# One softmax map per 64 partitions in the differential heads of a streaming-encoder layer

### Which function is being tuned?

```python
def differential_attention(q, k, v, lam, subln_w, lambda_init):    # 4 heads, 2 maps, 64 dims; v is 128 wide
    s = jnp.einsum('bqhtd,bkhtd->bhtqk', qi, k).astype(jnp.float32) * scale
    p = jax.nn.softmax(jnp.where(allowed, s, NEG_INF), axis=-1)
    a = p[:, :, 0] - lam * p[:, :, 1]
    return jnp.einsum('bhqk,bkhe->bqhe', a.astype(v.dtype), v)
    ...
    out = rmsnorm(out, subln_w, SUBLN_EPS) * (1.0 - lambda_init)

def reference(x, norm_w, w_in, sinks, lambda_q1, ..., w_o, final_norm_w):
    h = rmsnorm(x, norm_w[l], NORM_EPS)
    q_a, k_a, v_a, g_a, q_b, k_b, v_b, g_b = jnp.split(h @ w_in[l], SPLITS, axis=-1)
    ...   # rotary positions on q_a, k_a, q_b, k_b; lam from four vectors and lambda_init
    out_a = sliding_window_sink_attention(q_a, k_a, v_a, sinks[l]) * jax.nn.silu(g_a)
    out_b = differential_attention(q_b, k_b, v_b, lam, subln_w[l], lambda_init) * jax.nn.silu(g_b)
    x = x + jnp.concatenate([out_a, out_b], axis=-1) @ w_o[l]
    return rmsnorm(x, final_norm_w, NORM_EPS)
```

### Which lines change?

Scores now come map by map: each map of a head takes its own 1,024 columns of PSUM, all 128 own frames on partitions, with the map's 64 dimensions as the rows of the product. The queries are turned with the factor -SCALE, so the greatest score is a minimum, which VectorE finds in one pass per map that also adds the mask. ScalarE takes the exponentials per map. VectorE joins the maps in SBUF (map 0 plus weight times map 1, unnormalized), and eight plain transposes turn the joined map; the 1/sum of map 0 moves into the head's normalization and gate. The second map always sits in banks 2 and 3, the first in 0 and 1 or 4 and 5 by turns. All low halves are VectorE's. The heads' steps are interleaved anew, three input pieces land in the rotary buffers, which are idle until then, the ring of split pieces has eight slots for seven, and lambda's three steps lie in three places of the plan.

```diff
+        plan += {1: [("lamdot",)], 2: [("lamexp",)], 3: [("lambda",)]}.get(n, [])
...
-    plan += [("scores", 0), ("max", 0), ("rope", ("qa", 0)), ("exp", 0), ("own", "ga", 2, 4), ("norm", 0),
-             ("gate", "ga"), ("scores", 1), ("max", 1), ("sum", ("qa", 0)), ("window", 0),
-             ("weights", 0)]
-    splits(("gb", 0))
-    plan += [("exp", 1), ("weighed", 0), ("parted", 0), ("norm", 1), ("window", 1)]
-    splits(("gb", 1), ("gb", 2), ("gb", 3))
-    plan += [("weights", 1), ("weighed", 1)]
...
+    plan += [("scores", 0), ("max", 0), ("own", "ga", 1, 4), ("rope", ("qa", 0)), ("exp", 0), ("norm", 0), ("gate", "ga"),
+             ("scores", 1), ("weights", 0), ("max", 1), ("window", 0), ("exp", 1),
+             ("weighed", 0), ("parted", 0), ("norm", 1), ("sum", ("qa", 0))]
+    splits(("gb", 0), ("gb", 1))
+    plan += [("window", 1), ("scores", 2), ("weights", 1), ("wzero",), ("rope", ("ka", 0)), ("rope", ("ka", 1)), ("max", 2), ("exp", 2),
+             ("weighed", 1), ("parted", 1), ("sum", ("ka", 0)), ("sum", ("ka", 1)), ("norm", 2), ("own", "gb", 0, 2),
+             ("turn", ("ka", 0)), ("turn", ("ka", 1)), ("turned", ("ka", 0)), ("turned", ("ka", 1))]
+    splits(("gb", 2), ("gb", 3))
+    plan += [("scores", 3), ("weights", 2), ("max", 3), ("exp", 3), ("turn", ("qa", 0)), ("weighed", 2), ("parted", 2),
+             ("turned", ("qa", 0)), ("norm", 3), ("own", "gb", 2, 4)]
     splits(("h", 0))
+    plan += [("weights", 3), ("gate", "gb"), ("weighed", 3), ("parted", 3), ("wscores",), ("wsoftmax",)]
+    splits(("h", 1), ("vb", 0), ("h", 2))
...
+IN_ROPE = [("x", 5), ("x", 6), ("x", 7)]
-BEHIND = len(EARLY_PIECES) + EARLY_SLOTS
+BEHIND = len(EARLY_PIECES) + EARLY_SLOTS + len(IN_ROPE)
-PARTED_BY_DVE = (2, 3)
+PARTED_BY_DVE = (0, 1, 2, 3)
-FIRST_SLOTS, ALL_SLOTS = 6, 7
+FIRST_SLOTS, ALL_SLOTS = 6, 8
...
+            if piece in IN_ROPE:
+                return (rope_raw, rope_cos, rope_sin)[IN_ROPE.index(piece)][:].rearrange("p r c -> p (r c)")
...
-        def score_banks(h):
-            return ps[:, 3 * (h % 2):3 * (h % 2) + 2, :].rearrange("p b c -> p (b c)"), ps[:, 3 * (h % 2) + 2, :]
+        def score_banks(h, m):
+            first = 2 if m == 1 else 4 * (h % 2)
+            return ps[:, first:first + 2, :].rearrange("p b c -> p (b c)")
...
+                    if h >= 1:
+                        pe.wait_ge(exp_ok, 2 * h)
-                    for level, dst in ((B, sb), (A, sa)):
-                        for c in range(0, KEYS_OF[level], HALF):
-                            for n, (a, b) in enumerate(TERMS):
-                                mm = pe.matmul(dst[:, c:c + HALF], qbd[:, a, h, level, :], kT[:, b, h, c:c + HALF],
+                    for c in range(0, S, HALF):
+                        for n, (a, b) in enumerate(TERMS):
+                            for m in range(2):
+                                rows = slice(m * HD, (m + 1) * HD)
+                                mm = pe.matmul(score_banks(h, m)[:, c:c + HALF], q_b[rows, a, h, :], kT[rows, b, h, c:c + HALF],
...
-                    for level, dst, first in ((B, sb, 0), (A, sa, S)):
-                        for t in range(KEYS_OF[level] // P):
-                            mm = pe.matmul(dst[:, t * HD:(t + 1) * HD], prob[:, h % 2, first + t * P:first + (t + 1) * P],
-                                           comb[:, h % 2, level, :], start=True, stop=True)
+                    for t in range(NS):
+                        keys_t = slice(t * P, (t + 1) * P)
+                        tr = pe.transpose(score_banks(h, 0)[:, keys_t], prob[:, h % 2, 0, keys_t], ident[:])
...
+                    for m in range(2):
+                        act.wait_ge(max_ok, 2 * h + m + 1)
+                        nc.scalar.activation(prob[:, b, m, :], score_banks(h, m), ACT.Exp, scale=-1.0, bias=low[:, b, m:m + 1],
+                                             accum_out=rsum[:, b, m:m + 1]).then_inc(exp_ok, 1)
...
+                    for m in range(2):
+                        dve.wait_ge(scores_ok, 2 * h + m + 1)
+                        by_chunk = score_banks(h, m).rearrange("p (c s) -> p c s", s=CHUNK)
+                        nc.vector.tensor_tensor_reduce(out=by_chunk, in0=by_chunk, in1=hidden, scale=1.0, scalar=FAR, op0=ALU.add,
+                                                       op1=ALU.min, accum_out=low[:, b, m:m + 1]).then_inc(max_ok, 1)
...
-                        ins = nc.vector.tensor_scalar(comb[:, b, level, :], fold[:], rinv[:, b, level:level + 1], None, ALU.mult)
+                    link(nc.vector.tensor_scalar(weight[:, b:b + 1], rsum[:, b, 0:1], neg_lam[:, 0:1], rinv[:, h, 1:2], ALU.mult,
+                                                 ALU.mult))
+                    nc.vector.scalar_tensor_tensor(out=prob[:, b, 0, :], in0=prob[:, b, 1, :], scalar=weight[:, b:b + 1],
+                                                   in1=prob[:, b, 0, :], op0=ALU.mult, op1=ALU.add).then_inc(joined_ok, 1)
```

More of the change, by code:

```diff
@@ L42 @@
 NEG = -1e30
+FAR = 1e30
 FREQS = HD // 2
@@ L86, in make_plan @@
         plan += [("sum", ROPES[n + 2]), ("split", coming[n])]
+        plan += {1: [("lamdot",)], 2: [("lamexp",)], 3: [("lambda",)]}.get(n, [])
         if n == 3:
-            plan += [("half",), ("zero",)]
+            plan += [("half",)]
         plan += [("keys", t, half, half + KD // 2), ("turn", ROPES[n + 1])]
     splits(("qa", 1))
-    plan += [("turned", ROPES[5]), ("lambda",), ("keys", 7, KD // 2, KD), ("turn", ROPES[6])]
+    plan += [("turned", ROPES[5]), ("keys", 7, KD // 2, KD), ("turn", ROPES[6])]
     plan += [("rope", ROPES[7]), ("turned", ROPES[6]), ("own", "qb", 0, 3), ("sum", ROPES[7]), ("turn", ROPES[7])]
@@ L156 @@
 EARLY += [(piece, half * HALF, (half + 1) * HALF) for half in range(2) for piece in EARLY_PIECES[2:]]
-BEHIND = len(EARLY_PIECES) + EARLY_SLOTS
+BEHIND = len(EARLY_PIECES) + EARLY_SLOTS + len(IN_ROPE)
+NO_WAIT = [piece for piece in PIECES[len(EARLY_PIECES):BEHIND] if piece not in IN_ROPE]
 def raw_slot(n):
@@ L226, in build @@
         nw = keep("nw", [P, KD])
+        kaT = keep("kaT", [P, 2, 2, P], F32R)
         ss = keep("ss", [P, NS])
@@ L238, in build @@
         neg_sink = keep("neg_sink", [P, NG])
-        mx = keep("mx", [P, 2, 4])
+        low = keep("low", [P, 2, 2])
         rsum = keep("rsum", [P, 2, 2])
-        rinv = keep("rinv", [P, 2, 2])
-        comb = keep("comb", [P, 2, 2, HD])
+        rinv = keep("rinv", [P, NB, 2])
+        weight = keep("weight", [P, 2])
         wmx = keep("wmx", [P, 2, NG])
@@ L287, in build @@
             mixT = keep("mixT", [P, 2, KD, P], F32R, middle)
+            y = keep("y", [P, D], F32, middle)
+            mixB = keep("mixB", [P, NB, P], F32, middle)
+            junk = keep("junk", [P, D], F32, middle)
+            yw = keep("yw", [P, D], F32, middle)
         with ExitStack() as late:
-            keep("at_still", [P, 8, D], F32, late)
+            keep("at_and_qabd", [P, 8, D], F32, late)
             x_mine = keep("x_mine", [P, D], F32, late)
@@ L309, in build @@
         raw_in = [sem(f"raw_in{b}") for b in range(RAW_SLOTS)]
-        raw_early_in = [sem(f"raw_early_in{b}") for b in range(EARLY_SLOTS)]
+        raw_early_in = [sem(f"raw_early_in{n}") for n in range(len(EARLY_PIECES), BEHIND)]
         norm_in = sem("norm_in")
@@ L341, in build @@
         exp_ok = sem("exp_ok")
-        comb_ok = sem("comb_ok")
+        rinv_ok = sem("rinv_ok")
+        joined_ok = sem("joined_ok")
         weights_ok = sem("weights_ok")
@@ L457, in raw_of @@
             n = NUMBER[piece]
-            return raw_early[:, n - len(EARLY_PIECES), :] if n < BEHIND else raw[:, raw_slot(n), :]
+            if piece in IN_ROPE:
+                return (rope_raw, rope_cos, rope_sin)[IN_ROPE.index(piece)][:].rearrange("p r c -> p (r c)")
+            return raw_early[:, NO_WAIT.index(piece), :] if n < BEHIND else raw[:, raw_slot(n), :]
         def columns(piece, source, first, last):
@@ L510, in turn_places @@
                 yield kaT[:, 0, w, :], kaT[:, 1, w, :], bank[:, w * P:(w + 1) * P]
+            elif which[0] == "qb":
+                yield q_b[:, 0], q_b[:, 1], bank.rearrange("p (h s) -> p h s", h=NB)
             else:
@@ L515, in turn_places @@
                         src = bank.rearrange("p (h l s) -> p h l s", h=4, l=2)[rows, :, level, :]
[L516 to L519, removed]
+                        yield qabd[rows, 0, level, :, cols], qabd[rows, 1, level, :, cols], src
         def turn_count(which):
@@ L536, in mix_pair, with weights_of @@
             return ps[:, MIX_BANK[g], 0:2 * P].rearrange("p (h s) -> p h s", h=2)
+        def weights_of(h, part):
+            yield at_near[:, part, :, h].rearrange("p t l s -> p t (l s)"), at_raw[:, 0:NS].rearrange("p (t l) s -> p t (l s)", l=2)
+            yield at_far[:, part, :, h, :], at_raw[:, NS:, :]
         def turned_rest(waits, eng, h):
-            for i, (level, first) in enumerate(((B, 0), (A, NS))):
```

(69 more changed lines are left out.)

100 lines of the change are left out of this document (40 added, 60 removed).

### Where does the old version spend its time?

The page is one execution under the profiler, slowest core; times in us unless marked ns, Lnnn a source line. Parts: engine busy times, 40 slices in busy tenths (PEclk is TensorE's granted clock), DMA queues, the critical chain, the costliest instruction groups (busy, mean ns, idle before and its releaser), DMA issues.

```text
span 181.1 us, 2497 instructions; the slowest of 8 cores (175.2 to 181.1 us)
## 1 busy us (share of the span) xinstructions
PE 163.6 (90%) x894; PEld 140.5 (78%) x894; DVE 133.8 (74%) x229; ACT 106.3 (59%) x193; POOL 27.7 (15%) x41
## 2 busy tenths in 40 slices
PE   6869999999798969999969999999999999969960
PEld 6647888888575848889968869889888988868850
DVE  0527758582999899898997899897969259966261
ACT  4338774937995265927593076679576156754131
POOL 1000010441351200001240260042300000004011
PEclk9978999999999999999985999999999999999997
DMA  4999999896789545786037500305563903980003
GB/s 111 170 286 362 340 328 308 235 307 222 250 261 294 182 103 218 232 219 248 3 113 270 197 0 3 115 0 162 195 228 120 335 12 86 291 314 7 0 0 116
DMA packets 10811, 32.79 MB, mean 181 GB/s; under 512 B 1712, under 2 KB 2480, under 8 KB 10800
## 3 DMA queue, kind: packets, MB, share of 16 engines
q1 hardware_dynamic: 10512, 32.44, 56.1%
q10 hardware_dynamic: 288, 0.20, 0.3%
HBM read 32.11 MB, written 0.52 MB: 180 GB/s over the span
## 4 chain that ended last, share of the span: by engine, by line
PE 32%; DVE 30%; DMA 18%; ACT 6%; issue 6%; SPq 5%; POOL 1%; POOLq 0%; DVEq 0%; ACTq 0%
PE ps L754 12%; DMA raw<-in_pieces 10%; DMA raw_early<-in_pieces 8%; DVE ring_a L1036 6%; PE ps L601 5%; PE ps L814 4%; PE ps L710 3%; DVE x_pairs L1033 3%; SPq L569 3%; PE ps L719 3%; PE ps L771 2%; SPq L556 2%; DVE rope_cos L1054 2%; DVE rope_sin L1059 2%; DVE comb L1128 2%
## 5 line engine op out<-in xcount | busy, mean ns | idle before, releaser
L608 PE MATMUL ps<-wkb,x_pairs 128*128 128x512 f32 x192 | 47.5, 404 | 2.3 <-DVE x_pairs L1021 2.3
L608 PEld LDWEIGHTS ps<-wkb,x_pairs 128*128 128x128 f32 x192 | 36.5, 194 | 10.6 <-DVE x_pairs L1021 3.1
L1036 DVE TENSOR_TENSOR ring_a<-raw,ring_a 128x1024 fp32r<-128x1024 f32 x28 | 33.9, 1234 | 4.8 <-ACT ring_a L831 4.6
L754 PE MATMUL ps<-at,ring_a 128*128 128x512 f32 (+1 forms) x168 | 30.6, 339 | 0.1
L754 PEld LDWEIGHTS ps<-at,ring_a 128*128 128x128 f32 x168 | 26.3, 189 | 3.8 <-issue 0.3
L831 ACT ACTIVATE ring_a<-raw 128x1024 fp32r<-128x1024 f32 x28 | 28.6, 1056 | 0.9 <-DMA raw<-in_pieces 0.8
L601 PE MATMUL ps<-ring_a,x_pairs 128*128 128x512 f32 x90 | 22.0, 395 | 0.0
L601 PEld LDWEIGHTS ps<-ring_a,x_pairs 128*128 128x128 f32 x90 | 16.5, 188 | 3.3
L719 PE MATMUL ps<-comb,prob 128*128 128x64 f32 x96 | 13.2, 302 | 1.9 <-DVE comb L1128 1.9
L719 PEld LDWEIGHTS ps<-comb,prob 128*128 128x128 f32 x96 | 12.8, 216 | 2.6 <-DVE comb L1128 2.5
L925 ACT ACTIVATE prob<-ps,mx 128x1024 f32<-128x1024 f32 (+1 forms) x8 | 7.1, 898 | 12.2 <-DVE mx L1116 12.1
(11 more groups left out here) (147 smaller groups left out, 258.3 us busy)
## 6 DMA issues: line engine op xcount, KB each, us to landing
raw<-in_pieces SPq DMA_DIRECT2D x46, 512.0 KB, 4.8
raw_early<-in_pieces SPq DMA_DIRECT2D x8, 512.0 KB, 11.9
raw<-in_pieces SPq DMA_DIRECT2D x7, 256.0 KB, 9.7
x_mine<-in_x_own SPq DMA_DIRECT2D x1, 512.0 KB, 7.2
fin_w<-in_final_w SPq DMA_DIRECT2D x1, 512.0 KB, 8.0
out<-yw SPq DMA_DIRECT2D x1, 320.0 KB, 2.5
sin<-in_sin SPq DMA_DIRECT2D x1, 288.0 KB, 16.3
raw<-in_pieces SPq DMA_DIRECT2D x2, 128.0 KB, 3.4
```

Source lines behind the costliest of these rows:

```text
L608: mm = pe.matmul(ps[:, KEY_BANK[t], :], x_pairs[:, t % 4, a, k, t // 4 * P:(t // 4 + 1) * P], wkb[:, b, k, :], start=(k == 0 and n == 0), ...
L754: mm = pe.matmul(dst, hi_lo[a][:, t * P:(t + 1) * P], weights, start=(t == 0 and n == 0), stop=(t == NS - 1 and n == 2))
L1036: ins = nc.vector.tensor_tensor(lo, src, hi.bitcast(F32), ALU.subtract)
```

### How long did it take before?

| | before |
|---|---|
| time, median of 3 runs | 188.16 us (181.58 to 195.1) |
| the profiled execution's own time | 182.92 us |
| its span on the slowest core | 181.1 us |
| busy: TensorE, VectorE, ScalarE, GpSimd | 163.6, 133.8, 106.3, 27.7 us |
| mean granted TensorE clock, by core | 0.966 to 0.993 |
| input and output moved | 32.79 MB, 181 GB/s |

### Faster or slower?

The edit cost 2.7% of the run time.

The changed kernel is slower: it takes 1.027 times the kernel before (95% interval 1.020 to 1.034). The medians of all executions, 186.91 us (185.02 to 187.68, six) after and 187.88 us (181.58 to 195.1, six) before, do not show it, because the chip ran several executions of the kernel before in a slower state, some per cent longer, and the ratio leaves these out. The profiled execution took 186.13 us, its span 184.2 us.

A forecast was written before the change was run, and what follows sets the result against it. TensorE and VectorE taking turns bound the stretch, which gained nothing. Elsewhere, 1 to 2 us from loads and 1 to 2 from lambda and queries took the profiled 182.9 us to 180, range 173.5 to 189.

The forecast's parts named there:

- Work taken from TensorE alone can give back at most VectorE's idle time: First scores to first gather: relieving TensorE returns at most 2.4 us in 20, some 4.5 in about 38.
- VectorE's work grows by some 4 us: Same stretch: joins, masking and two heads' low halves from GpSimd, less one split moved behind, add some 4 us.
- With the idle time closed, the stretch ends about where it did: First scores to first gather, about 38 us: VectorE's added work of some 4 us closes its idle time, length about unchanged.
- 1 to 2 us from the earlier loads and 1 to 2 us from lambda's steps and the queries' turn: Elsewhere: earlier first query piece, 1 to 2 us; lambda's round trip and four half-height query rotations, another 1 to 2.
- The way to be slower that was named, at 187 us: In the stretch: TensorE's clock falls and VectorE still waits for each head's exponentials, ending at 187 us; chance of slower 0.20.

### Why was the prediction wrong?

The main cause of the measured 2.7% is VectorE's queue between the first pass over scores and the first gather. That stretch went from a median of 36.5 us to 41.6 us on the eight cores, and the start before it won only 1.4 us. In the medians the 5.2 us are 3.8 us more work of VectorE and 1.4 us more idle time; on a core that had run at full clock before, 7.2 us are 4.8 us of work and 2.4 us of idle time. With only the order of the plan's steps changed again, so that VectorE does not wait there, the stretch took 37.3 us and the kernel 1.0035 times the time before. The prediction's sum had nothing for this stretch and 2 to 4 us of gain elsewhere. A "low half" below is the part of a float32 operand that VectorE subtracts once ScalarE has copied the high half.

- **"Work taken from TensorE alone can give back at most VectorE's idle time": right, as far as the runs go.** TensorE was relieved more than forecast. Transposes cost 6.1 us for 13.2 with the products they replaced. Per head, nine score products of 128 rows took 2.20 us and twelve of 64 rows take 1.66 us: two row halves overlap. In the trace both products of a pair start within 0.01 us of each other, and a pair starts every 0.23 us, as often as one product of 128 rows did. The Trainium skill says of this, in "TensorEngine Tiling (Array Packing)", section "Overview", that a contraction of at most 64 rows can run up to twice as fast in tiles; the trace agrees, with two products starting where one did. None of it reached the end of the stretch.
- **VectorE's work grows by some 4 us: right in sum, with sizes that partly cancelled.** It grew by 4.8 us on a core at full clock before. Four joins of 1.28 us and two more heads' low halves of about 1.03 us came as forecast. The passes over scores with their minimum grew by 0.1 us per head where 0.4 was estimated, and the last head's low halves cost 1.3 us that the sum did not have (GpSimd, below). With the joins narrowed to an eighth of their columns the stretch was 2.5 us shorter.
- **"With the idle time closed, the stretch ends about where it did": the step that failed.** VectorE's idle time did not close, it grew to 4.3 us: from 3.9 us on the core whose rows the prediction had read, from 1.9 us on one at full clock. In the new order of the plan the high half of a head's turned weights stands, in ScalarE's queue, behind both exponentials of the next head, and VectorE waits for it with its low half as the next thing to do: 0.92 us in each of three heads. With only the order of steps changed, on top of the moved gate below, VectorE's idle time fell from 5.0 to 1.7 us, the stretch from 40.5 to 37.3 us and the ratio from 1.015 to 1.0035 (0.998 to 1.009). The prediction added VectorE's work and never walked the new order of one head through two engines.
- **No term for what GpSimd runs beside VectorE in the new order: wrong.** A step of the plan was moved so that GpSimd's three passes over a gate run beside VectorE's last low halves, which then took 1.11 and 1.26 us instead of 0.69 and 0.42, on the path to the gather. With that step put back alone, the stretch was 1.1 us shorter, but the way from the first pass over scores to the output projection only 0.3 us, as VectorE's pass over the gate came later instead. The ratio there, 1.015 (1.006 to 1.025), does not stand clear of 1.027 (1.020 to 1.034).
- **1 to 2 us from the earlier loads and 1 to 2 us from lambda's steps and the queries' turn: half wrong.** The loads and lambda's steps alone, put into the kernel before, measured 1.0005 (0.995 to 1.006) and started the stretch no earlier. The first query piece was issued 3 us earlier in the median of eight cores, and its split began no earlier (41.2 us for 40.8). So the slot did not set its landing; most likely transfers ahead of it did, for the DMA engines were busy 0.87 to 0.92 of the time from 27 to 43 us, but no run took those away. The 1.4 us by which the stretch began earlier most likely go with the queries, whose low halves take one pass of 0.69 us where four half-height passes took 1.53 us with 0.74 us of wait ahead; that part was not run by itself.
- **The way to be slower that was named, at 187 us, had two conditions: a lower clock of TensorE, and VectorE waiting for each head's exponentials.** The number came near, in part by luck. Waits did matter, but for the high halves queued behind the exponentials; VectorE's waits for the exponentials themselves were 0.2 us in all. TensorE's clock did fall (0.84 to 0.88 in the stretch), but with 38 idle products that held it at 0.97 to 1.00 the stretch stayed at 41.6 us and the ratio at 1.026.

### What carries over to other kernels?

Where one engine is busy for nine tenths of a stretch, a change that lightens another engine is judged by the busy engine's ledger, and its idle time is not a reserve: write down the new order of one pipeline step on every engine it crosses, and look for a result that is queued behind the next step's work. When a pipelined version loses, try the order of its steps before its arithmetic; here order gave back 4.3 of the 5.2 us of the stretch, and 3.4 of 5.6 us as far as the output projection. Follow a moved step beyond the stretch that it leaves: one that won 1.1 us there kept 0.3. Before moving work to or from GpSimd, look at what VectorE runs beside it.

### What did the runs show of the hardware?

With VectorE and GpSimd both reading two inputs in SBUF, each was slowed as if it took turns: with two heads' low halves back on GpSimd its own pass took 2.37 us, against a mean of 1.29 us for the same form before, and VectorE's query sum beside it took 1.78 us for 0.68, ending 0.55 us after GpSimd's pass. So the move of 2.1 us of work off VectorE left VectorE busy 1.0 us longer and the stretch only 0.4 us shorter. GpSimd's fill of 1.81 us with zeros, which reads nothing, ran beside a split that took its usual 1.21 us. The Trainium skill, "SBUF — State Buffer", section "SBUF: two separate sides", has the rule: the port pair that the two engines share is locked for a whole instruction, and a VectorE instruction with two SBUF inputs takes part only against a GpSimd instruction that reads SBUF. The trace agrees for these instructions: the query sum waited for GpSimd's low half, and the split did not wait for the fill.

VectorE's scalings, which read one tensor, waited for GpSimd as well, and one of them for such a fill. In the page before the change, the mean of a group hid one case: the comb scalings have a mean of 457 ns, but most pairs took 0.42 us on the chain and one, beside GpSimd's low half, 2.07 us. Another is a scaling of two columns beside the fill, 1.73 us where it took 0.17 in other heads (core 7 before, GpSimd, then VectorE):

```profile
103.21 1.81 POOL L1280 MEMSET qabd<- 128x2048 f32 x1 [10.46 <-PE ps L710]
103.31 1.73 DVE L1116 TENSOR_SCALAR mx<-mx 128x2 f32<-128x2 f32 x1
```

The scaling ends 0.02 us after the fill. So it depends on the kind of VectorE instruction, too, which of GpSimd's work holds it up.
